# The experts' loop in plain fp32 with 64-column stationary tiles in place of split fp32r products

### What is the reference?

```python
D_MODEL, SEQ, N_EXPERTS, TOP_K, D_EXPERT = 1024, 256, 16, 2, 1536

def expert_block(args):
    xb, e = args
    return (jax.nn.silu(xb @ w_g[e]) * (xb @ w_u[e])) @ w_d[e]

y_blk = lax.map(expert_block, (x_blk, block_e)).reshape(-1, d)
y = y_blk[dest].reshape(n_tok, TOP_K, d) * weight[..., None].astype(h.dtype)
return jnp.sum(y, axis=1)
```

### What does the change do?

The experts' weights stay in fp32 and are read by TensorE as they arrive. The stationary tile has 64 columns, the 64 slots. In the products of gate and up, two tiles of the same tokens stand side by side, one writing to partitions 0 to 63 of a PSUM bank for gate, the other to partitions 64 to 127 for up; on the way down the two sides are the halves of the output's columns. For this the host packs 512 columns of gate and 512 of up beside one another into each half. The roundings, the rests and the fold matrix fall away; the copied results are turned by transposes of 128 columns, and so are the gathered tokens, which are now gathered as rows of two sides. The three first slabs of the next stage are loaded as soon as halves 10, 12 and 14 of the last block have been read.

The diff, cut to its core:

```diff
-                name = ("w_exp_gate", "w_exp_up")[n % 2]
-                experts[ex, n] = slab_rows(inputs[name][0, ex], slice(n // 2 * BANK, (n // 2 + 1) * BANK))
+                rows, cols = slice(n % 2 * 4 * P, (n % 2 + 1) * 4 * P), slice(n // 2 * BANK, (n // 2 + 1) * BANK)
+                side_by_side = [inputs[name][0, ex, rows, cols] for name in ("w_exp_gate", "w_exp_up")]
+                experts[ex, n] = slab_rows(np.concatenate(side_by_side, axis=1), slice(0, 2 * BANK))
...
-        def gather_chunks(pe, bank, chunks):
-
-            for k in chunks:
-                for t in range(NT):
-                    mm = pe.matmul(bank[:, k * SLOTS:(k + 1) * SLOTS], h2[:, t, k * P:(k + 1) * P],
-                                   sel[:, t, 0:SLOTS], start=t == 0, stop=t == NT - 1)
+        def gather_rows(pe, bank):
+
+            for t in range(NT):
+                for side in range(2):
+                    mm = pe.matmul(bank[side * SLOTS:(side + 1) * SLOTS, :], sel[:, t, 0:SLOTS],
+                                   h2[:, t, side * BANK:(side + 1) * BANK], start=t == 0, stop=t == NT - 1)
+            return mm
+
+        def turn_rows(pe, bank, rows):
+
+            for j in range(KC // 2):
+                mm = pe.transpose(bank[:, j * P:(j + 1) * P], rows[:, j * P:(j + 1) * P], ident)
...
-            if h < 12 and h % 2 == 1:
-                e.wait_ge(m["scalar_full"], MOE_A * i + h // 2 + 1)
+            if h in (3, 7, 11):
+                e.wait_ge(m["scalar_full"], MOE_A * i + h // 4 + 1)
             elif h == 17:
                 e.wait_ge(m["scalar_full"], MOE_A * i + MOE_A)
             else:
-                e.wait_ge(m["slab_used"], 11 * i + (h // 2 + 1 if h < 12 else h - 5))
-
-        def expert_high(e, i, h, after=None):
-
-
-            whole, high = expert_half(h)
+                e.wait_ge(m["slab_used"], MOE_USED * i + h - min(h // 4, 3) + 1)
...
-            e.activation(fr(high), whole, ACT.Copy).then_inc(S("expert_high"), 1)
-
-        def expert_halves(e, high, i, halves):
-
-            for h in halves:
-                whole, high_ = expert_half(h)
-                if high:
-                    same = [q for q in range(h) if HIGH_PLACE[q] == HIGH_PLACE[h]]
-                    expert_high(e, i, h, (i + 1, same[-1]) if same else None)
-                else:
-                    e.wait_ge(S("expert_high"), 18 * i + h + 1)
-                    e.tensor_tensor(fr(whole), whole, fr(high_).bitcast(F32), ALU.subtract).then_inc(S("expert_split"), 1)
+            pe.wait_ge(arrived, 32 * i + earlier + 16 * (h // PIECES + 1))
+            return expert_half(h).rearrange("p (k s) n -> p k s n", s=2)
...
-                        mm = pe.matmul(psv[:, 2 * t + side, :], selwT[:, t * P:(t + 1) * P],
-                                       ye[:, side * BANK:(side + 1) * BANK], start=False, stop=last)
+                        rows = slice(side * SLOTS, (side + 1) * SLOTS)
+                        mm = pe.matmul(psv[:, 2 * t + side, :], selwT[rows, t * P:(t + 1) * P], ye[rows, :],
+                                       start=False, stop=last)
...
-                def up_or_gate(n):
+                def gate_and_up(n):
+
+
                     bank = A.open()
-                    for k in range(KC):
-                        if k % 4 == 0:
-                            high, low = expert_weights(2 * n + k // 4, 4)
-                        pe.matmul(bank, xgT[:, k, :], high[:, k % 4], start=k == 0, stop=False)
-                        mm = pe.matmul(bank, xgT[:, k, :], low[:, k % 4], start=False, stop=k == KC - 1)
-                        if k == KC - 1:
-                            A.close(mm)
-                        elif k % 4 == 3:
+                    for q in range(4):
+                        w = expert_weights(pe, i, 4 * n + q)
+                        for j in range(2):
+                            k = 2 * q + j
+                            for s in range(2):
+                                mm = pe.matmul(bank[s * SLOTS:(s + 1) * SLOTS, :], xgT[:, k % 4, k // 4, :], w[:, j, s],
+                                               start=k == 0, stop=k == KC - 1)
+                        if q < 3:
                             mm.then_inc(m["slab_used"], 1)
-
-                def folded(n, copied):
-
-
-                    A.copied(copied - 1)
-                    bank = V.open()
-                    for j in range(8):
-                        mm = pe.matmul(bank[:, j * SLOTS:(j + 1) * SLOTS], gate_up[:, n % 2, j // 4, j % 4 * P:(j % 4 + 1) * P],
-                                       const("fold"), start=True, stop=True)
-                    V.close(mm)
+                    A.close(mm)
+
+                def turned(n):
+                    A.copied(n)
+                    V.close(turn_rows(pe, V.open(), gate_up[:, n % 2]))
 
                 pe.wait_ge(S("xg_ready"), i + 1)
-                up_or_gate(0)
-                up_or_gate(1)
+                gate_and_up(0)
                 pe.wait_ge(S("ye_ready"), i + 1)
                 combine()
                 pe.wait_ge(S("slots_ready"), i + 1)
-                for t in range(NT):
-                    V.close(pe.transpose(V.open()[:, 0:P], selw[:, t, :], ident))
-                up_or_gate(2)
-                folded(0, 2)
-                up_or_gate(3)
-                up_or_gate(4)
-                folded(1, 4)
-                up_or_gate(5)
+                bank = V.open()
+                for t in range(NT):
+                    mm = pe.transpose(bank[:, t * P:(t + 1) * P], selw[:, t, :], ident)
+                V.close(mm)
+                gate_and_up(1)
+                turned(0)
+                gate_and_up(2)
                 pe.wait_ge(S("slots_ready"), i + 2)
-                gather(V)
-                banks = [A.open() for _ in range(2)]
-                steps = FE // P
-
-                def down(k, side, high, low):
-
-                    cols = slice(side * BANK, (side + 1) * BANK)
-                    pe.matmul(banks[side], actT[:, k, :], high[:, k % 2, cols], start=k == 0, stop=False)
-                    return pe.matmul(banks[side], actT[:, k, :], low[:, k % 2, cols], start=False, stop=k == steps - 1)
-
-                for k in range(0, steps, 2):
+                V.close(gather_rows(pe, V.open()))
+                rows_use = V.n - 1
+                turned(1)
+                turned(2)
+                bank = A.open()
+                for k in range(FE // P):
                     if k == 4:
-                        folded(2, 6)
+                        V.copied(rows_use)
+                        V.close(turn_rows(pe, V.open(), xg_rows))
                     if k % 4 == 0:
-                        pe.wait_ge(S("actT_ready"), 3 * i + k // 4 + 1)
-                    weights = expert_weights(12 + k // 2, 2)
-                    if k < steps - 2:
-                        for j in range(2):
-                            for side in range(2):
-                                mm = down(k + j, side, *weights)
+                        pe.wait_ge(S("act_ready"), 3 * i + k // 4 + 1)
+                    if k % 2 == 0:
+                        w = expert_weights(pe, i, 12 + k // 2)
+                    for s in range(2):
+                        mm = pe.matmul(bank[s * SLOTS:(s + 1) * SLOTS, :], actT[:, k, :], w[:, k % 2, s],
+                                       start=k == 0, stop=k == FE // P - 1)
+                    if k % 2 == 1 and k < FE // P - 1:
                         mm.then_inc(m["slab_used"], 1)
-                    else:
-                        for side in range(2):
-                            down(k, side, *weights)
-                            A.close(down(k + 1, side, *weights))
+                A.close(mm)
...
-                def high_parts(*halves):
-                    expert_halves(e, True, i, halves)
-
-                def copied(n, which):
-                    A.give(e.activation(gate_up[:, n % 2, which, :], A.take(), ACT.Copy))
+
+                def copied(n):
+                    A.give(e.activation(gate_up[:, n % 2], A.take(), ACT.Copy))
...
-                high_parts(3, 4, 5, 6)
-                copied(0, 0)
-                high_parts(7)
-                for t in range(NT):
-                    V.give(e.activation(selwT[:, t * P:(t + 1) * P], V.take()[:, 0:P], ACT.Copy), wait=t == NT - 1)
-                e.sem_inc(S("selwT_ready"), 1)
-                copied(0, 1)
-                high_parts(8, 9)
-                copied(1, 0)
+                    use = GATE_UP_USES[n]
+                    e.wait_ge(m["vector_full"], MOE_V * i + 2 + use + 1)
+                    gate = moe_vector_banks[use % 2].rearrange("p (j b n) -> p j b n", b=2, n=SLOTS)[:, :, 0, :]
+                    e.activation(gact[:, n], gate, ACT.Silu).then_inc(S("gact_ready"), 1)
+
+                copied(0)
+                copied(1)
                 silu(0)
-                high_parts(10, 11)
-                copied(1, 1)
-                high_parts(12)
```

(172 more changed lines are left out.)

### What does the profiler show before the change?

The page is one execution under the profiler, slowest core; times in us unless marked ns, Lnnn a source line. Parts: engine busy times, 40 slices in busy tenths (PEclk is TensorE's granted clock), DMA queues, the critical chain, the costliest instruction groups (busy, mean ns, idle before and its releaser), DMA issues.

```text
span 2934.3 us, 43206 instructions
## 1 busy us (share of the span) xinstructions
PE 2788.4 (95%) x15771; PEld 2337.0 (80%) x15771; DVE 1948.9 (66%) x2151; ACT 1576.2 (54%) x1592; POOL 181.6 (6%) x209
## 2 busy tenths in 40 slices
PE   6999999999999999979999999999999999999997
PEld 2576787777777777769897998799898989977996
DVE  5435676999999999964686465655446864565554
ACT  4343455787878787853555444434335554444442
POOL 0000010000000000000082000000000730000000
PEclk9899998999999999998999999999999999999999
DMA  9422446999999999953342015444534330144544
GB/s 351 169 86 87 180 157 238 384 388 388 386 388 384 388 385 389 387 213 119 141 166 97 27 55 196 176 174 163 186 140 148 144 115 30 37 179 161 206 173 179
DMA packets 78970, 613.18 MB, mean 209 GB/s; under 512 B 14977, under 2 KB 20673, under 8 KB 23778
## 3 DMA queue, kind: packets, MB, share of 16 engines
q1 hardware_dynamic: 78818, 611.09, 54.7%
HBM read 610.02 MB, written 1.05 MB: 208 GB/s over the span
## 4 chain that ended last, share of the span: by engine, by line
issue 47%; PE 34%; DVE 8%; POOL 5%; ACT 3%; DMA 2%; POOLq 0%; DVEq 0%; ACTq 0%; SPq 0%
PE psum_scalar L1736 5%; PE psum_scalar L1737 5%; DVE weight_slabs_rounded L1695 2%; PE psum_vector L533 2%; PE psum_vector L535 2%; PE psum_vector L534 2%; PE psum_scalar L533 2%; POOL arena L3307 2%; PE psum_scalar L534 2%; PE psum_scalar L535 2%; PE psum_scalar L560 2%; ACT arena_rounded L1684 2%; PE psum_vector L1709 2%; POOL arena L3310 2%; DVE weight_slabs_rounded L459 1%
## 5 line engine op out<-in xcount | busy, mean ns | idle before, releaser
L2103 DVE TENSOR_TENSOR weight_slabs_rounded<-weight_slabs,arena_rounded 128x2048 fp32r<-128x2048 f32 x208 | 477.8, 2307 | 369.4 <-ACT arena_rounded L2100 307.9
L2100 ACT ACTIVATE arena_rounded<-weight_slabs 128x2048 fp32r<-128x2048 f32 x208 | 396.1, 1913 | 424.7 <-PE psum_vector L535 270.7
L533 PE MATMUL psum_vector<-arena_rounded,arena_rounded 128*128 128x512 f32 (+3 forms) x1312 | 478.2, 364 | 19.5 <-DVE weight_slabs_rounded L2103 19.3
L533 PE MATMUL psum_scalar<-arena_rounded,arena_rounded 128*128 128x256 f32 (+1 forms) x1456 | 472.9, 325 | 21.0 <-DVE weight_slabs_rounded L2103 16.7
L1695 DVE TENSOR_TENSOR weight_slabs_rounded<-weight_slabs,arena_rounded 128x2048 fp32r<-128x2048 f32 x195 | 437.9, 2286 | 17.8 <-ACT arena_rounded L1684 9.8
L1684 ACT ACTIVATE arena_rounded<-weight_slabs 128x2048 fp32r<-128x2048 f32 x195 | 368.0, 1910 | 51.4 <-PE psum_scalar L1737 22.8
L535 PE MATMUL psum_vector<-arena_rounded,arena_rounded 128*128 128x512 f32 (+3 forms) x960 | 374.2, 390 | 0.0
L534 PE MATMUL psum_vector<-weight_slabs_rounded,arena_rounded 128*128 128x512 f32 x880 | 347.1, 394 | 0.0
L1736 PE MATMUL psum_scalar<-arena_rounded,arena_rounded 128*128 128x512 f32 x768 | 310.1, 404 | 18.6 <-DVE weight_slabs_rounded L1695 10.6
L533 PEld LDWEIGHTS psum_scalar<-arena_rounded,arena_rounded 128*128 128x128 f32 x1456 | 280.8, 193 | 52.3 <-issue 13.3
L533 PEld LDWEIGHTS psum_vector<-arena_rounded,arena_rounded 128*128 128x128 f32 (+1 forms) x1312 | 255.1, 194 | 63.0 <-DVE weight_slabs_rounded L2103 25.3
(11 more groups left out here) (487 smaller groups left out, 4697.2 us busy)
## 6 DMA issues: line engine op xcount, KB each, us to landing
weight_slabs<-in_layer_slabs SPq DMA_DIRECT2D x103, 2048.0 KB, 7.7
weight_slabs<-in_expert_slabs SPq DMA_DIRECT2D x195, 1024.0 KB, 8.1
arena<-in_expert_slabs SPq DMA_DIRECT2D x96, 1024.0 KB, 7.8
weight_slabs<-in_mixer_slabs SPq DMA_DIRECT2D x32, 2048.0 KB, 7.4
weight_slabs<-in_layer_slabs SPq DMA_DIRECT2D x6, 1024.0 KB, 5.5
arena<-in_mem SPq DMA_DIRECT2D x3, 1024.0 KB, 12.5
arena<-in_b_gate SPq DMA_DIRECT2D x6, 512.0 KB, 8.2
constants<-in_constants SPq DMA_DIRECT2D x1, 1025.0 KB, 5.5
```

The source lines that it names most:

```text
L533: pe.matmul(out, left[0], right[0], start=start, stop=False)
L2100: e.activation(fr(high), low, ACT.Copy).then_inc(S("weights_high"), 1)
L2103: e.tensor_tensor(fr(low), low, fr(high).bitcast(F32), ALU.subtract).then_inc(S("weights_split"), 1)
```

### How long did it take before?

| | |
|---|---|
| time, median of 3 runs | 2934.35 us (2933.24 to 2938.81) |
| span of the profiled execution | 2934.3 us |
| PE busy | 2788.4 us (95%), x15771 |
| PE weight loads busy | 2337.0 us (80%) |
| DVE busy | 1948.9 us (66%) |
| ACT busy | 1576.2 us (54%) |
| DMA | 613.18 MB, mean 209 GB/s |
| DMA rate in the slices from about 514 to 1247 us | 384 to 389 GB/s |
| landing of a half of the experts' weights | 8.1 us (the places in weight_slabs), 7.8 us (those in arena) |

### What was predicted before the run?

It took TensorE, fed by the rounding, to bound the experts' loop at 48.6 us a block. Saving 50 us in 16 blocks, some 6 us before and half of 10 us after gave about 61 us: 2,873 us, range 2,835 to 2,950 us.

### Faster or slower?

New time over old: 0.9711, so faster.

The kernel after takes 2850.19 us (median of 4 runs, 2848.15 to 2852.86), the kernel before 2936.58 us beside it. The ratio is 0.9711, with a 95% interval of 0.9697 to 0.9724: 86.4 us less. The forecast was 2,873 us in a range of 2,835 to 2,950 us.

The account below looks back on a forecast made before the run.

Parts of the forecast that it names:

- Two 64-column tiles run at once: Experts' loop, gate, up and down: paired tiles overlap, 32.4 to 37 us a block; one after the other, 76 us a block.
- The transfers then set the turn at about 420 GB/s: Experts' loop: DMA needs 44.9 us a block at 420 GB/s, TensorE 44 to 48 us; 45.5 us taken.
- 144 instructions of 512 columns: Experts' loop, 72 plain fp32 products a block, recorded as 144 instructions: 32.4 us paired, 37 us at the mixer's ratio.
- A transpose of fp32: Experts' loop, turning: 36 records a block at 0.116 us each, 4.2 us.
- the products of gathering and combining: Experts' loop: at most 16 records a block, 7.2 us unpaired.
- What held the old loop: Experts' loop before: TensorE, fed by the rounding, frees the pieces too slowly; transfers at 388 GB/s could go faster.
- The start: Before the first block of the experts' loop: three splits fall away, some 6 us saved.
- The end: After the loop's last piece: transfers stand still for 10 us; half of that expected back.
- The sum of the forecast: Whole kernel: savings in the blocks and around the loop, about 61 us.
- The terms of the turns: Experts' loop: 3.1 us saved in each block, 50 us in 16.

### Why was the prediction right, and where it missed?

The main cause of the 86.4 us: the experts' loop, in which the engines waited for one another at 48.80 us a turn, is now set by the transfers of the weights, at 44.72 us in the later turns and 44.23 us on the mean, and 15 turns of 4.57 us less are 68.6 us. The transfers can set it because two 64-column tiles at once bring TensorE to 38.1 us a turn, and because the roundings and rests of the other two engines are gone. What shows it: with three quarters of the weights fetched, all products kept, the turn of the new kernel fell to 38.13 us, and the whole to 2757.56 us; and the new kernel's trace has TensorE waiting for weights to land, where the old one's has no wait for the DMA in the loop.

- **Two 64-column tiles run at once.** This was forecast from eight instructions of such tiles in the token mixer, which took 1.02 us instead of 1.8 us, and it held. With both tiles of most pairs put on the same half of the array, and nothing else changed, the turn was 62.14 us and the kernel took 3141.44 us, slower than before. This is the step on which faster or slower hung.
- **The transfers then set the turn at about 420 GB/s.** Right: 422 GB/s through the loop. The turn was put at 45.5 us, since TensorE was reckoned at 44 to 48 us, as long as the transfers. That term was sized too high: with three quarters of the weights fetched, TensorE needs 38.1 us a turn. Its 144 instructions of 512 columns take 32.5 us of them, the lower end of the 32.4 to 37 us that were forecast. A transpose of fp32 is one record and not two (20 in 3.3 us, 0.165 us each, so 18 cost 3.0 us and not 4.2 us), and the products of gathering and combining, taken unpaired at 7.2 us, run at once too: eight records of combining stand in 1.99 us where they took 3.70 us before. So the transfers alone set the later turns, nine halves that lay ready shortened the first two, and 68.6 us came from the turns instead of 50 us.
- **What held the old loop.** The forecast said that TensorE, fed by the rounding, frees the places too slowly. That TensorE is the limit was too narrow: in the chain of work that ended last, each step followed back to what released it, TensorE has 29.7 us of a turn of 48.8 us, VectorE 8.4 and ScalarE 4.7. Without 24 of its 144 products a turn, all on the way down, where that chain holds only 2.1 us of TensorE's, the old kernel took 2935.18 us, no less than before; with VectorE relieved of nearly all of six of its 18 subtractions, 2928.78 us; with both 2918.21 us. The two stood about 2 us apart (47.0 us of TensorE's busy time in a turn, 44.9 us of VectorE's), and where TensorE lost work, it idled and its clock fell to half for a part of the turn (0.92 and 0.93 on the mean). With both relieved, thirteen or fourteen products a turn started every 0.43 us instead of 0.23 us, some 2.7 us of the 3 us by which that turn (47.7 us) missed the transfers' 44.7 us. I take it that the clock gave most of the time back, an estimate, as no run held the clock. What the relief of each engine, and of ScalarE, would be worth at the full clock stays open; the new kernel takes work off all three together, and its clock in the loop stays at 1.00.
- **It was not the traffic of the roundings.** With 14 of the 18 roundings and 13 of the 18 subtractions a block put back as work that nobody reads, the new kernel took 2851.47 us, at 422 GB/s; and the old kernel had a stretch of 20 us at 420 GB/s with VectorE busy for 19.48 us of it.
- **The start.** Some 6 us before the first block were forecast, since the splits of three halves into rounded part and rest fall away. The first product of the loop starts only 1.5 us earlier: TensorE clears four PSUM banks there, from 481.8 to 488 us, mostly at the lower clock, and in the old kernel this lasted until 489.3 us, when the splits were done as well. The work up to the first result's copy became 10.5 us shorter, which the sum had not: it finds nine halves ready, and takes TensorE's 38.4 us.
- **The end.** Half of the 10 us in which the transfers stood still was forecast; the time from the last copy to the next stage's first product fell by 7.6 us, from 14.9 to 7.3 us. The last half needs no split, and the next stage's slabs are fetched while the way down still runs.

The sum of the forecast was 61 us and the measured one is 86.4 us, inside the range. The direction and the new limit were right. The terms of the turns and of the end were sized too small, that of the start too large (6 us, where 1.5 us came), the shorter first turn was not in the sum, and the limit of the old loop was read too narrowly.

### What carries over to other kernels?

Where a product has only 64 stationary columns, ask what the other half of the array does: two tiles with their results on the two halves of the partitions share the time of one, plain fp32 included, and that can pay for leaving out a split into parts with all its work on other engines. A busy share above 90% on two engines (here 96% on TensorE and 92% on VectorE) does not name the one to relieve: relieving one moved the old kernel by 0.3% at most, and the gain came when the whole chain fell below the transfers. A DMA that is busy for 98% of the time need not be at its limit; look for short stretches at a higher rate, here 420 beside 388 GB/s on the mean.

### What did the runs show of the hardware?

- Less work for TensorE can lower its clock. In the old kernel without 24 products a turn, the granted clock fell from 1.00 to 0.50 after a window with TensorE busy for 1.40 of 4 us, and fp32r products of 512 columns then started every 0.43 us instead of 0.23 us. The Trainium skill says in "TensorE: Matmul & The Clock Gate", under "Part 1: The HAM clock gate", that the clock follows how busy the engine has just been. The trace agrees, with 0.50 right behind the idle time.
- Products whose stationary tiles have 64 rows, on the two halves of the rows, run at once as well: eight records of combining start two by two, a pair every 0.43 us, and take 1.99 us; with 128 rows in the kernel before they took 3.70 us.
- ScalarE and VectorE at 135 and 152 busy us of 200, on operands in SBUF, took nothing from transfers at 422 GB/s: the rate is the same with both nearly idle (16 and 21 us).
